# Start of an encoder layer reordered: x ahead of w_ada on two DMA queues, w_ada as TensorE's stationary operand; angle steps and the return of x placed anew

## The edit

Of the first half of x, even blocks now go on SyncE's queue ahead of `w_ada`, odd blocks on ScalarE's. For the first two column groups TensorE takes the `w_ada` tiles themselves as stationary operand, with one column of silu(c) moving, and accumulates over k; VectorE's scaling of them is gone. VectorE writes the normed first half of x into the buffers of the second half, which is loaded once these have been read; the modulation is split between ScalarE (even blocks) and VectorE (odd blocks). ScalarE runs a small Silu ahead of it. The angle steps move to the first six slots of the down products, the sines to the seventh, and the pieces of x that come back are each released by a further branch product. The core of the diff:

```diff
+    def x_load(eng, c):
+        eng.dma_start(out=X1[:, 0:2, c, :], in_=x_v[:, c, 0:1024].rearrange("p (g s) -> p g s", g=2)).then_inc(
+            XL[0][c].sem, XL[0][c].up('in', 16))
+
     def sp_prologue(sp):
         sp.dma_start(out=PA, in_=pa_d).then_inc(PAL.sem, PAL.up('all', 16))
+        for c in range(0, NCH, 2):
+            x_load(sp, c)
         for g in range(2):
             for k in range(NCH):
                 i = g * NCH + k
                 sp.dma_start(out=ADP[i], in_=wada_d[i * 128:(i + 1) * 128, :]).then_inc(
                     WAL[g][k].sem, WAL[g][k].up('in', 16))
+        sp.wait_ge(ADA.sem, ADA.at(1))
+        sp_ada_load(sp, 2, 0)
+        sp_ada_load(sp, 2, 1)
         for c in range(NCH):
+
+            for g in range(2):
+                mod_wait(sp, g, c)
...
     def act_x_loads(act):
-        for c in range(NCH):
-            act.dma_start(out=X1[:, 0:2, c, :], in_=x_v[:, c, 0:1024].rearrange("p (g s) -> p g s", g=2)).then_inc(
-                XL[0][c].sem, XL[0][c].up('in', 16))
+        for c in range(1, NCH, 2):
+            x_load(act, c)
...
+    def mod_wait(eng, g, c):
+
+        s = HTV if c % 2 else HTD
+        eng.wait_ge(s.sem, s.at((0, g, c)))
...
     def dve_ada_term(dve, g, k):
-        acc = ACCA[g] if g < 2 else ACCA[0]
-        if g < 2:
-            dve.wait_ge(WAL[g][k].sem, WAL[g][k].at('in'))
-            src = ADP[g * NCH + k]
-        else:
-            i = g * NCH + k
-            dve.wait_ge(WSTL[i % 2].sem, WSTL[i % 2].at((g, k)))
...
+    def pe_ada_direct(pe, g, k):
+
+        if g == 0 and k == 0:
+            pe.wait_ge(SIC.sem, SIC.at('silu'))
+        pe.wait_ge(WAL[g][k].sem, WAL[g][k].at('in'))
+        for j in range(8):
+            mm = pe.matmul(ada_ps(g)[:, j:j + 1], lhsT=ADP[g * NCH + k][:, j * 128:(j + 1) * 128], rhs=SC[:, k:k + 1],
+                           start=(k == 0 and j == 0), stop=(k == NCH - 1), skip_group_check=True)
+        if k == NCH - 1:
+            mm.then_inc(ADA.sem, ADA.up(g))
...
-    ADA_PLACES = ([(0, 'u', i) for i in range(2 * NFC) if i % 2 or i == 38]
-                  + [(0, 'd', i) for i in range(0, 2 * NCH, 2)]
-                  + [(1, 'u', i) for i in range(2 * NFC - 2) if i % 2 == 0 or i in (35, 37, 39, 41)])
+    ADA_PLACES = ([(0, 'u', i) for i in range(9, 2 * NFC) if i % 2 or i in (30, 38)]
+                  + [(0, 'd', i) for i in range(2 * NCH) if i % 2 == 0 or i == 7]
+                  + [(1, 'u', i) for i in range(2 * NFC - 2) if i % 2 == 0 or i > 30])
...
+        if n == 0 and g < 2:
+            dve.tensor_tensor(out=X1[:, 2 + g, c, :], in0=xblk(n, g, c), in1=FRS[0][g], op=ALU.mult).then_inc(
+                NMU.sem, NMU.up((n, g, c)))
+            return
...
+        src = X1[:, 2 + g, c, :] if n == 0 and g < 2 else FTM[scr(n)][c % 2]
+        act.activation(out=dst, in_=src, func=AF.Identity, scale=NA[:, k * 8 + c:k * 8 + c + 1],
                        bias=MOD[:, 3 * k * 8 + c:3 * k * 8 + c + 1]).then_inc(HTD.sem, HTD.up((n, g, c)))
+
+    def dve_modulate_first(dve, g, c):
+        dve.wait_ge(NMU.sem, NMU.at((0, g, c)))
+        dve.tensor_scalar(out=HTG[0][g][:, c, :], in0=X1[:, 2 + g, c, :], scalar1=NA[:, c:c + 1], scalar2=MOD[:, c:c + 1],
+                          op0=ALU.mult, op1=ALU.add).then_inc(HTV.sem, HTV.up((0, g, c)))
...
-                    pool.wait_ge(ADV.sem, ADV.at((1, NCH - 1)))
+                    pool.wait_ge(ADA.sem, ADA.at(1))
...
-                pe_square_sum(pe, n, g)
-            pe_ada(pe, 0)
-            pe_ada(pe, 1)
+                for k in range(NCH):
+                    pe_ada_direct(pe, g, k)
+                    if g == 0 and k in (5, 7):
+                        pe_square_sum(pe, n, (k - 5) // 2)
...
+            act.activation(out=LTMP[:, 6:7], in_=CT[:, 0:1], func=AF.Silu).then_inc(SIC.sem, SIC.up('again'))
             act.wait_ge(MODS.sem, MODS.at(('na', n)))
             for g in range(2):
-                for c in range(NCH):
+                for c in range(0, NCH, 2):
                     act_modulate(act, n, g, c)
...
+            m0 = 12 if n == 0 and tg == 0 else 4
...
-                if extra and 4 <= m < 36 and m % 2 == 0:
-                    act_square(act, nn, ng + (m - 4) // 16, (m - 4) // 2 % NCH)
+                if extra and m0 <= m < m0 + 32 and m % 2 == 0:
+                    act_square(act, nn, ng + (m - m0) // 16, (m - m0) // 2 % NCH)
...
+                        if i == 6:
+                            act_tables(act)
...
-                for c in range(NCH):
-                    dve_ada_term(dve, g, c)
-                    if c:
-                        dve_square_add(dve, n, g, c)
-            dve_mod(dve, 0)
-            dve_mod(dve, 1)
+                for c in range(1, NCH):
+                    dve_square_add(dve, n, g, c)
             for g in range(2):
                 for c in range(NCH):
                     dve_normed(dve, n, g, c)
+                dve_mod(dve, g)
+            dve.wait_ge(MODS.sem, MODS.at(('na', n)))
+            for g in range(2):
+                for c in range(1, NCH, 2):
+                    dve_modulate_first(dve, g, c)
...
-        if i == 1:
+        if i == 0:
...
-        for base, dst, shift, w in ((4, RTS, 0.0, 's'), (9, RTC, math.pi / 2, 'c')):
+        for base, dst, shift, w in ((2, RTS, 0.0, 's'), (4, RTC, math.pi / 2, 'c')):
...
+        pool.wait_ge(NMU.sem, NMU.at(('m', 0, NCH - 1)))
+        pool.wait_ge(SPL[0].sem, SPL[0].at('out'))
...
     def sp_back(sp):
-        for g in range(4):
-            if g == 0:
-                sp.wait_ge(TZ.sem, TZ.at(('y', 15)))
-                sp.wait_ge(MMC.sem, MMC.at((0, 1, 0)))
-            if g == 2:
-
-                sp.wait_ge(WOM.sem, WOM.at((0, NCH - 1, WORDER[0][1])))
-            sp.wait_ge(SPL[g].sem, SPL[g].at('out'))
-            for c in range(0, NCH, 2):
+        sp.wait_ge(TZ.sem, TZ.at(('y', 15)))
+        for hf in range(2):
+            for k in range(8):
+                g, c = 2 * hf + k // 4, k % 4 * 2
+                if hf and k == 0:
+
+                    sp.wait_ge(WOM.sem, WOM.at((0, NCH - 1, WORDER[0][1])))
+
+                sp.wait_ge(MMC.sem, MMC.at((hf, k // 2 + 1, MORDER[hf][1])))
+                sp.wait_ge(SPL[g].sem, SPL[g].at('out'))
                 sp.dma_start(out=X2[:, g, c:c + 2], in_=x1_d[g * 128:(g + 1) * 128, c * 512:(c + 2) * 512].rearrange(
...
-        act_tables(act)
```

More of the change, by code:

```diff
@@ L172, in write_program @@
     ADP += [view(156 * K + i * 4 * K, F32, [1024]) for i in range(5)]
-    ACCA = [view(194 * K + i * 4 * K, F32, [1024]) for i in range(2)]
+    ACCA = view(194 * K, F32, [1024])
     ADS = [view(198 * K + i * 4 * K, F32, [1024]) for i in range(2)]
@@ L251, in write_program @@
                                         sig('norm_rs'), sig('norm_mult'), sig('norm_ht'))
+    HTV = sig('norm_ht_dve')
     UPA, UPB, SIL, GLU, DWN, RES = (sig('up_a'), sig('up_b'), sig('silu'), sig('glu'), sig('down'), sig('residual'))
@@ L305, in dve_ada_term @@
     def dve_ada_term(dve, g, k):
-        acc = ACCA[g] if g < 2 else ACCA[0]
-        if g < 2:
-            dve.wait_ge(WAL[g][k].sem, WAL[g][k].at('in'))
-            src = ADP[g * NCH + k]
-        else:
-            i = g * NCH + k
-            dve.wait_ge(WSTL[i % 2].sem, WSTL[i % 2].at((g, k)))
-            src = ADS[i % 2]
+        i = g * NCH + k
+        src, acc = ADS[i % 2], ACCA
+        dve.wait_ge(WSTL[i % 2].sem, WSTL[i % 2].at((g, k)))
         if k == 0:
-            if g == 0:
-                dve.wait_ge(SIC.sem, SIC.at('silu'))
-            if g >= 2:
-                dve.wait_ge(ADA.sem, ADA.at(0 if g == 2 else g - 1))
+            dve.wait_ge(ADA.sem, ADA.at(0 if g == 2 else g - 1))
             dve.tensor_scalar(out=acc, in0=src, scalar1=SC[:, 0:1], scalar2=None, op0=ALU.mult).then_inc(
@@ L332, in pe_ada @@
             pe.wait_ge(MODS.sem, MODS.at(('mod', 0 if g == 2 else g - 1)))
-        acc = ACCA[g] if g < 2 else ACCA[0]
+        acc = ACCA
         for j in range(8):
@@ L373, in sp_ffn1 @@
     def sp_ffn1(sp):
-        sp.wait_ge(ADA.sem, ADA.at(1))
-        sp_ada_load(sp, 2, 0)
-        sp_ada_load(sp, 2, 1)
         for tg in range(2):
@@ L475, in act_modulate @@
         dst = HT[g][:, c, :] if n == 'm' else HTG[n][g % 2][:, c, :]
-        act.activation(out=dst, in_=FTM[scr(n)][c % 2], func=AF.Identity, scale=NA[:, k * 8 + c:k * 8 + c + 1],
+        src = X1[:, 2 + g, c, :] if n == 0 and g < 2 else FTM[scr(n)][c % 2]
+        act.activation(out=dst, in_=src, func=AF.Identity, scale=NA[:, k * 8 + c:k * 8 + c + 1],
                        bias=MOD[:, 3 * k * 8 + c:3 * k * 8 + c + 1]).then_inc(HTD.sem, HTD.up((n, g, c)))
+    def dve_modulate_first(dve, g, c):
+        dve.wait_ge(NMU.sem, NMU.at((0, g, c)))
+        dve.tensor_scalar(out=HTG[0][g][:, c, :], in0=X1[:, 2 + g, c, :], scalar1=NA[:, c:c + 1], scalar2=MOD[:, c:c + 1],
+                          op0=ALU.mult, op1=ALU.add).then_inc(HTV.sem, HTV.up((0, g, c)))
```

(26 more changed lines are left out.)

## The computation

```python
# one layer, per sequence (BATCH 8, SEQ 2048, D_MODEL 1024, D_FF 2816)
def swiglu(h, w1, w3, w2):
    return (silu(h @ w1) * (h @ w3)) @ w2

mod = (silu(c) @ w_ada[l] + b_ada[l]).reshape(b, 9, 1, D_MODEL)
sh1, sc1, g1, sh2, sc2, g2, sh3, sc3, g3 = [mod[:, i] for i in range(9)]
h = rmsnorm(x, norm_ffn1[l]) * (1.0 + sc1) + sh1
x = x + 0.5 * g1 * swiglu(h, ffn1_w1[l], ffn1_w3[l], ffn1_w2[l])
h = rmsnorm(x, norm_mix[l]) * (1.0 + sc2) + sh2
x = x + g2 * token_mixing(h, positions, ...)   # needs cos and sin of positions * inv_freq
h = rmsnorm(x, norm_ffn2[l]) * (1.0 + sc3) + sh3
x = x + 0.5 * g3 * swiglu(h, ffn2_w1[l], ffn2_w3[l], ffn2_w2[l])
```

## Where the time went without the edit

| what | before |
| --- | --- |
| measured, median of 3 (lowest) | 1745.28 us (1743.85) |
| profiled execution, its own time | 1750.26 us |
| its span on the slowest core (all cores 1738.7 to 1748.5) | 1748.5 us |
| TensorE matmuls busy | 1604.5 us, 92% |
| VectorE / ScalarE / GpSimd busy | 765.8 / 637.3 / 267.2 us |
| share of TensorE in the chain that ended last | 81% |
| moved by DMA in the first two of 40 slices (43.7 us each) | 256 and 239 GB/s, engines 99% and 90% busy |

### One profiled run, no edit

The page is one execution under the profiler, slowest core; times in us unless marked ns, Lnnn a source line. Parts: engine busy times, 40 slices in busy tenths (PEclk is TensorE's granted clock), DMA queues, the critical chain, the costliest instruction groups (busy, mean ns, idle before and its releaser), DMA issues.

```text
span 1748.5 us, 28582 instructions; the slowest of 8 cores (1738.7 to 1748.5 us)
## 1 busy us (share of the span) xinstructions
PE 1604.5 (92%) x9917; PEld 806.9 (46%) x10072; DVE 765.8 (44%) x1460; ACT 637.3 (36%) x973; POOL 267.2 (15%) x350
## 2 busy tenths in 40 slices
PE   0399999999999798999999889998999999999999
PEld 0244444444444354556555554443444444444444
DVE  2544434344446584655566785344532222222111
ACT  1432212222123666777766783213512221211100
POOL 0000101000101251101245452101100001000100
PEclk9999999999999998999999999999999999999999
DMA  9946758777929012000100226655264454744633
GB/s 256 239 111 145 164 143 174 167 149 148 189 62 161 17 25 37 2 2 2 26 2 9 35 34 130 112 103 114 37 109 72 73 91 92 143 73 76 111 70 94
DMA packets 60970, 166.20 MB, mean 95 GB/s; under 512 B 6560, under 2 KB 10784, under 8 KB 60832
## 3 DMA queue, kind: packets, MB, share of 16 engines
q0 software_dynamic: 34416, 92.32, 33.8%
q1 hardware_dynamic: 24240, 67.85, 12.3%
q10 hardware_dynamic: 2176, 4.19, 0.9%
HBM read 239.87 MB, written 16.78 MB: 147 GB/s over the span
## 4 chain that ended last, share of the span: by engine, by line
PE 81%; DMA 6%; issue 5%; DVE 4%; ACT 2%; POOL 1%; ACTq 1%; DVEq 0%; POOLq 0%; SPq 0%
PE pp L535 16%; PE pp L563 16%; PE pp L539 16%; PE pp L843 8%; PE pp L1080 6%; PE pp L1550 5%; PE pp L1051 4%; PE pp L1595 3%; DMA arena<-xT 2%; DMA arena<-w_ada 2%; PE pp L1573 1%; PE pp L1564 1%; PE pp L335 1%; PE pp L932 1%; DVE arena L466 1%
## 5 line engine op out<-in xcount | busy, mean ns | idle before, releaser
L535 PE MATMUL pp<-arena 128*128 128x512 bf16 x1379 | 335.7, 383 | 11.3 <-DVE arena L632 4.8
L539 PE MATMUL pp<-arena 128*128 128x512 bf16 x1379 | 333.0, 382 | 1.9 <-issue 0.4
L563 PE MATMUL pp<-arena 128*128 128x512 bf16 x1379 | 303.3, 379 | 1.5
L632 DVE TENSOR_TENSOR arena<-arena,pp 128x512 bf16<-128x512 f32 x176 | 120.9, 688 | 404.9 <-PE pp L539 384.8
L590 ACT ACTIVATE arena<-pp 128x512 f32<-128x512 f32 x176 | 105.0, 597 | 477.9 <-PE pp L535 464.3
L1061 ACT ACTIVATE arena<-pp 128x1024 bf16<-128x1024 f32 x256 | 250.5, 1022 | 70.7 <-PE pp L1051 69.3
L535 PEld LDWEIGHTS pp<-arena 128*128 128x128 bf16 x1408 | 138.4, 99 | 180.2 <-issue 19.1
L539 PEld LDWEIGHTS pp<-arena 128*128 128x128 bf16 x1408 | 138.7, 99 | 168.8 <-issue 5.2
L563 PEld LDWEIGHTS pp<-arena 128*128 128x128 bf16 x1408 | 137.8, 98 | 167.5 <-issue 2.9
L843 PE MATMUL pp<-arena 128*128 128x512 bf16 (+1 forms) x849 | 173.7, 352 | 18.2 <-ACT arena L861 7.9
L1080 PE MATMUL pp<-arena 128*128 128x129 bf16 x2048 | 160.8, 221 | 9.2 <-DVE arena L1101 9.2
(11 more groups left out here) (141 smaller groups left out, 1274.0 us busy)
## 6 DMA issues: line engine op xcount, KB each, us to landing
arena<-w_ada SPq DMA_DIRECT2D x72, 512.0 KB, 8.2
arena<-f1w POOLq DMA_DIRECT2D x44, 512.0 KB, 9.2
arena<-f2w POOLq DMA_DIRECT2D x44, 512.0 KB, 8.4
x_kept<-arena SPq DMA_DIRECT2D x32, 256.0 KB, 7.8
arena<-x_kept SPq DMA_DIRECT2D x16, 512.0 KB, 14.7
outT<-arena SPq DMA_DIRECT2D x16, 512.0 KB, 6.8
arena<-f1w POOLq DMA_DIRECT2D x16, 384.0 KB, 13.2
arena<-f2w POOLq DMA_DIRECT2D x16, 384.0 KB, 12.5
```

What stands on the lines that cost most here:

```text
L535: mm = pe.matmul(ps(2 * q), lhsT=W1s[n][j % 3][:, k, fl * 128:(fl + 1) * 128], rhs=HTG[n][half][:, k, :], start=(k == 0), stop=(k == NCH - 1))
L539: mm = pe.matmul(ps(2 * q + 1), lhsT=W3s[n][j % 3][:, k, fl * 128:(fl + 1) * 128], rhs=HTG[n][half][:, k, :], start=(k == 0), stop=(k == N ...
L563: mm = pe.matmul(ps(4 + half), lhsT=W2s[n][j % 2][:, f, dl * 128:(dl + 1) * 128], rhs=GT[n][:, f, half * 512:(half + 1) * 512], start=(f = ...
L632: dve.tensor_tensor(out=GT[n][:, f, half * 512:(half + 1) * 512], in0=SL[n][q], in1=ps(2 * q + 1), op=ALU.mult).then_inc(GLU.sem, GLU.up(( ...
```

## Timing with the edit

The edit hardly moved the run time (-0.29%).

| what | before | after |
| --- | --- | --- |
| measured, median of 20 runs each | 1748.17 us | 1743.39 us |
| ratio after to before, 95% interval | | 0.9971 (0.9962 to 0.9979) |
| span of the profiled execution, slowest core | 1748.5 us | 1743.3 us |
| its spans over the 8 cores | 1738.7 to 1748.5 | 1732.8 to 1743.3 |
| TensorE matmuls busy | 1604.5 us | 1658.6 us |

A forecast was written before the change was run, and what follows sets the result against it. The prediction took TensorE to bound the span except at its start and a few joints. Start 0, sines 3 and return of x 7 us gave 1745 - 0 - 3 - 7 = 1735 us, range 1715 to 1746.

The forecast's parts named there:

- The faster modulation: At the start: split modulation feeds TensorE at once, so 32 up products take 9 to 12 us instead of 17.7.
- The pace of the one-column products: At the start: 256 passes stay at the slow clock's 6.83/32 us each, 54.6 us in all.
- No cost from the start: One-column products run from near 24 to 83 us; up products run freely near 95 us as before: 0 us gained.
- the denser angle steps: In the down products: some 3 us more VectorE work per 4.8 us down product, which it can just carry.
- The sines: At the mixer's head: sines with their table load leave the chain, 1.28 + 0.61 + 0.52, about 3 us saved.
- The return of x: Where x meets the branch weights: the 6.8 us wait for w_br mostly goes, 7 us saved in the sum.
- The way to the other side: At the start: one-column products raise the clock, up products start 20 us sooner, 1714 us; faster by over 2%: chance 0.07.

## Afterwards

### Why the prediction was right and wrong

**The size.** Forecast were 10 us (1745 to 1735) and a range of 1715 to 1746 us; measured were 5 us, a ratio of 0.9971 (0.9962 to 0.9979), at 1743.39 us. The time lies in the range and within 2%, and the kernel is faster, but only by half of what was said.

**The main cause.** The change shortens two waits of TensorE, at the head of the mixer and where x comes back, and lengthens the start. With those two parts alone, on the old start, the kernel took 0.9936 (0.9914 to 0.9957) of the time before, 11 us less; with the new start too, 0.9971. The start loses because TensorE now multiplies the `w_ada` tiles itself, in 256 one-column passes of 0.213 us each, at its lower clock. On the slowest core they begin at 30.8 us, when the first tile lands, and end at 88.9, where the passes of before ended at 77.7; from 60 us on the DMA moves only 24 GB/s, so it is the passes and not the transfers that decide when the modulation can begin. The faster modulation takes 6.5 us of these 11 back, and 4.8 us of loss are left.

**The pace of the one-column products: right.** The prediction took 6.83/32 us per pass from the 32 passes of before and argued that they would not raise the clock. 58 us of TensorE work without a pause, all but four passes of it one column wide, did not, and with 80 wide products ahead the granted clock fell from 1.00 to 0.50 within 7 us of the first narrow pass, and the pass slowed from 0.112 us to the same 0.213. For the full clock the prediction had read a row of weight loads, 16 in 1.97 us or 0.123 us each, which is near that. In the Trainium skill, the page "TensorE: Matmul & The Clock Gate", section "What's actually happening", has the clock at 1.2 GHz by default and released by activity; the two levels are those of this trace, and the runs add that being busy in the timeline was not enough here.

**No cost from the start: the step that failed.** The prediction let the one-column products begin near 24 us (x and 1 MB of weights at 256 GB/s), end at 83, and TensorE run freely from 95 us as before, so it put the start at 0. They began at 30.8 us on the slowest core (30.7 to 34.1 on the others), ended at 88.9, and the up products that come after the first 32 began at 100.25 us against 95.46. The 24 us do not come out of their own terms: x and the weights are 5.2 MB, 20.5 us at 256 GB/s, and the rate is that of the first 43.7 us. Over the first 24 us it was 203 GB/s in the changed kernel. And the first `w_ada` tile (0.5 MB), which the sum left out, took 24.1 us from issue to landing: by 30.7 us the core had moved 7.2 MB, and 1.8 MB of that were `w_ada`, so tiles behind it had moved in part before it was complete. Cost at the first down product: 5.3 us, where 0 was said. The faster modulation was as forecast: from the last one-column product to the 33rd up product it took 11.3 us, instead of 17.8, where 9 to 12 had been said.

**Two small slow-downs after it: missed.** The first is in the up products of the second token half. The streamed `w_ada` tiles begin later and crowd toward its end; TensorE waits 4.8 us for the last scaled sum there, against 3.9 for VectorE at that place before, and the stage is 1.3 us longer. It is 1.5 us longer with the angle steps and sines put back, and 0.3 with the old start and the old places of the tiles, so it belongs to the start or to the places that came with it, which no run separates. The prediction said nothing of it. The second is in the down products behind them. VectorE carried the denser angle steps without a pause of TensorE, as forecast; but GpSimd's table products, which now follow the sines into the down products, held up a normed block there, and TensorE waited 1.3 us for the residual sum behind it. That stage is 1.5 us longer, also with the old start.

**The sines: right in place, half the size.** Said were 3 us for the sines with their table load, from 1.28 + 0.61 + 0.52, which add up to 2.4 and leave the first of the three sines out; from the table load to the last sine it was 3.4 us. Measured were 6.3 us of the mixer's head, and 6.6 when angle steps and sines alone were put back. What hung on the sines was GpSimd: four table products of 12.9 us in all, during which VectorE's normed blocks took 13.32 us for 3.5 us of work and TensorE waited 7.9 us. The Trainium skill has the rule for it (page "SBUF — State Buffer", section "SBUF: two separate sides"): VectorE with two SBUF inputs and GpSimd share a pair of ports that one of them holds for a whole instruction, and the other waits. The trace of before agrees: four VectorE products in a row each ended 0.5 to 0.6 us behind the end of one GpSimd product. In the changed kernel the wait was longer than one instruction: a product that takes 0.68 us took 7.99, and ended only behind the third GpSimd product. Why it got in after each in one kernel and not in the other stays open.

**The return of x: right in the main.** Said were 7 us; the stage is 6.9 us shorter, and with the bursts put back alone the kernel took 1.0017 (1.0007 to 1.0028) of the time before, 8 us more than the changed one, 5.0 of them in this stage. So 1.9 of the 6.9 us are not shown to be the bursts'. The sum took the wait of 6.8 us from the slowest core; on others it was 4.7 to 6.7 us. It left out what the clock adds: a single long wait brought it down to 0.93 over 50 us, and the sixteen products behind the wait took 5.36 us instead of 3.62.

**Luck.** Without its start the prediction would have looked better than it was: two parts worth 10 us were forecast, and with the old start they measured 11. But the sines were worth twice what was said, and the slow-down of the down products that comes with them, 1.5 us, was not in the sum.

**The way to the other side.** Had the one-column products run at full clock, the prediction said, the kernel would take 1714 us. With 80 wide products ahead of them and one after every second column, the core that kept the clock through all of them spanned 1717.1 us and the one that kept it nearly to their end 1720.8, those that lost it earlier up to 1747.0. The estimate of the price was close, and in the changed kernel, without wide products, the passes stayed at the slow pace on every core.

What stays open: why the same mixture of narrow and wide products keeps the clock on some cores and not on others. A denser mixture was not tried.

### What to carry to other kernels

Moving work to an engine that stands idle is free only until that work ends later than what it replaced: price it at the engine's pace in that stage, and let it begin when its own transfer lands, not when the bytes before it are through. A TensorE pass with one moving column is far from free: here it took 0.213 us at the lower clock, half of the 0.43 us of a pass with 512 columns in bf16, so the 256 passes cost 54.7 us where 32 had cost 6.8. When a small step is taken off a chain, list what other engines start behind it: the 3.4 us of sines carried 13 us of GpSimd products that held up VectorE.

### What the runs showed of the hardware that was not expected

- TensorE busy without a pause for 58 us, with one-column f32 passes but for four, stayed at the pace of its lower clock (0.213 us a pass). After a burst of 80 wide products the granted clock was 1.00 until 35 us and 0.50 from 40 us on, with narrow passes alone from 33.2 us; these took 0.112 us each at the one level and 0.213 at the other.
- One program on eight cores: behind a burst of 80 wide products, with one 512-column product per two columns, one core kept the full clock through all 38 us of them and another until some 5 us before their end (spans 1717.1 and 1720.8 us), the others lost it on the way (1728.4 to 1747.0 us).
- A VectorE product of 0.68 us with both inputs in SBUF did not get in between GpSimd products that follow one another: it started at 541.77 us and ended at 549.76, after three of them (541.40 to 549.21), not after the first, and as long on all eight cores. In the kernel before, four such products in a row did get in, one behind each of four GpSimd products of 2.0 to 4.3 us.
- A wait of 6.8 us cost TensorE more than its length: the granted clock was 0.93 over the 50 us around it, and the sixteen products behind it took 5.36 us instead of 3.62; three waits of at most 1.8 us left it at 1.00. With x put back in bursts, single waits of 2.7 to 4.8 us brought it to 0.50 on all eight cores.
